# Two weight roundings per layer go from GpSimd to ScalarE, and their splits one attention step earlier

## The diff under test

The rounding of the two chunks leaves GpSimd's program and enters ScalarE's. ScalarE does it at the end of attention steps 12 and 13 in layer 0 (6 and 5 from the end) and at the end of steps 4 and 6 in layer 1 (6 and 4 from the end). `lead` is the function that ScalarE uses for other chunks already: it waits for TensorE's last use of the buffer and for the chunk's DMA, then copies. The four remainder halves on VectorE start one step earlier: steps 13 to 16 instead of 14 to 17 in layer 0, and 5 to 8 instead of 6 to 9 in layer 1.

```diff
+OUT_LEAD = ((-6, -5), (-6, -4))
 END_SPIN = 15
-OUT_SPLIT = -4
+OUT_SPLIT = -5
...
+                    if n - attention_steps(l) in OUT_LEAD[l]:
+                        lead(("out", l, OUT_LEAD[l].index(n - attention_steps(l))))
                     if l and n in (SHIFT_STEP, SHIFT_STEP + 1):
...
             def split_half(chunk, half):
                 n, c = slot_of[chunk], split_of[chunk]
-                dve.wait_ge(*pool_done.at(("lead", chunk)))
+                dve.wait_ge(*act_done.at(("lead", chunk)))
...
-                for i in range(2):
-                    chunk = ("out", l, i)
-                    n, c = slot_of[chunk], split_of[chunk]
-                    pool.wait_ge(*pe_done.at(last_product(split_chunks[c - SPLIT])))
-                    pool.wait_ge(sem_slot[n % RING], 16 * (n // RING + 1))
-                    g.tensor_copy(w_hi[:, c % SPLIT], chunk_view(chunk)).then_inc(*pool_done.tick(("lead", chunk)))
```

## What the kernel has to compute

```python
px = split_cols(hx @ w_in[l])
m_x, m_c = mlstm_mixer(px[0:5], pc[0:5], b_gates[l], g_mlstm[l], not last)
d_x, d_c = diff_attention(px[5], px[6], px[7], pc[5], pc[6], pc[7], lam, lam_init, g_subln[l], not last)
c_x = conv_mixer(px[8], w_dw[l], b_dw[l], g_conv_ln[l], b_conv_ln[l])
x = x + mod_x[2] * (jnp.concatenate([m_x, d_x, c_x], axis=-1) @ w_out[l])
...
def attend(q, k, v):
    s = jnp.einsum('bhcqd,bhckd->bhcqk', q, k, preferred_element_type=F32) * scale
    p = jax.nn.softmax(s, axis=-1)
    a = p[:, :, 0] - lam * p[:, :, 1]
    return jnp.einsum('bhqk,bhkv->bhqv', a, v.astype(F32))
```

## Where the time went without the edit

| what | value |
|---|---|
| time, median of 3 | 1410.77 us (1409.49 to 1411.48) |
| the profiled execution's own time | 1410.77 us |
| its span | 1409.0 us |
| PE busy | 1368.2 us, 97% |
| DVE busy | 967.2 us, 69% |
| ACT busy | 621.1 us, 44% |
| POOL busy | 195.7 us, 14% |
| chain that ended last | PE 89%, DVE 5%, DMA 3%, ACT 2%, issue 1% |
| granted TensorE clock | 0.992 |

### Profiler output for the unedited kernel

The page is one execution under the profiler, slowest core; times in us unless marked ns, Lnnn a source line. Parts: engine busy times, 40 slices in busy tenths (PEclk is TensorE's granted clock), DMA queues, the critical chain, the costliest instruction groups (busy, mean ns, idle before and its releaser), DMA issues.

```text
span 1409.0 us, 20777 instructions
## 1 busy us (share of the span) xinstructions
PE 1368.2 (97%) x7860; PEld 1133.5 (80%) x7860; DVE 967.2 (69%) x1449; ACT 621.1 (44%) x989; POOL 195.7 (14%) x140
## 2 busy tenths in 40 slices
PE   6999999999999999999999989999999999999996
PEld 4778788678788888888889889688888888888885
DVE  3756886664634443353549697759898898898895
ACT  3434234552501100010015443656767777777774
POOL 0039990010000000000001990100000000000000
PEclk9999999999999999999999999999999999999998
DMA  9344553542322322222334222339977977977930
GB/s 396 140 191 180 180 180 119 215 176 90 120 90 90 113 97 90 90 100 88 112 119 166 90 90 90 120 113 426 397 295 308 368 297 304 368 297 310 351 142 30
DMA packets 30738, 265.51 MB, mean 188 GB/s; under 512 B 3408, under 2 KB 3536, under 8 KB 4944
## 3 DMA queue, kind: packets, MB, share of 16 engines
q1 hardware_dynamic: 30672, 264.58, 49.6%
HBM read 263.52 MB, written 1.05 MB: 188 GB/s over the span
## 4 chain that ended last, share of the span: by engine, by line
PE 89%; DVE 5%; DMA 3%; ACT 2%; issue 1%; SPq 0%; DVEq 0%; ACTq 0%
PE ps L551 40%; PE ps L1075 18%; PE ps L1095 9%; PE ps L900 5%; PE ps L573 3%; PE ps L1039 2%; PE ps L741 2%; DMA sb_arena<-mod 2%; PE ps L780 2%; PE ps L799 1%; PE ps L558 1%; PE ps L706 1%; PE ps L600 1%; PE ps L790 1%; PE ps L1083 1%
## 5 line engine op out<-in xcount | busy, mean ns | idle before, releaser
L551 PE MATMUL ps<-sb_h_hi,sb_w_hi 128*128 128x512 f32 (+1 forms) x640 | 242.0, 378 | 3.5 <-DVE sb_h_lo L1660 2.4
L551 PE MATMUL ps<-sb_h_hi,sb_w_lo 128*128 128x512 f32 (+1 forms) x640 | 240.0, 375 | 0.0
L551 PE MATMUL ps<-sb_h_lo,sb_w_hi 128*128 128x512 f32 (+1 forms) x640 | 239.7, 375 | 0.0
L551 PEld LDWEIGHTS ps<-sb_h_hi,sb_w_hi 128*128 128x128 f32 x640 | 121.3, 189 | 29.1 <-DVE sb_h_lo L1660 2.8
L1075 PE MATMUL ps<-sb_egu_lo,sb_h_lo 128*128 128x512 f32 (+1 forms) x384 | 144.4, 376 | 0.0
L551 PEld LDWEIGHTS ps<-sb_h_hi,sb_w_lo 128*128 128x128 f32 x640 | 121.1, 189 | 21.7
L551 PEld LDWEIGHTS ps<-sb_h_lo,sb_w_hi 128*128 128x128 f32 x640 | 121.4, 190 | 20.8
L1659 DVE CAST sb_w_hi<-sb_arena 128x2048 fp32r<-128x2048 f32 (+1 forms) x37 | 44.2, 1195 | 131.1 <-PE ps L551 118.0
L2189 DVE TENSOR_TENSOR sb_ew_lo<-sb_arena,sb_ew_hi 128x1024 fp32r<-128x1024 f32 x88 | 106.9, 1215 | 12.8 <-ACT sb_ew_hi L1491 12.8
L2180 DVE TENSOR_TENSOR sb_egu_lo<-sb_arena,sb_con_r 128x1024 fp32r<-128x1024 f32 x96 | 113.4, 1213 | 1.2 <-ACT sb_con_r L1480 0.8
L2323 POOL TENSOR_SCALAR sb_arena<-sb_arena,sb_small 128x512 f32<-128x512 f32 (+1 forms) x60 | 106.7, 1779 | 5.9
(11 more groups left out here) (348 smaller groups left out, 2997.5 us busy)
## 6 DMA issues: line engine op xcount, KB each, us to landing
sb_arena<-experts SPq DMA_DIRECT2D x89, 1536.0 KB, 8.7
sb_arena<-mod SPq DMA_DIRECT2D x48, 1024.0 KB, 5.1
sb_arena<-in SPq DMA_DIRECT2D x24, 1024.0 KB, 5.5
sb_arena<-gate SPq DMA_DIRECT2D x11, 1024.0 KB, 4.8
sb_arena<-up SPq DMA_DIRECT2D x11, 1024.0 KB, 4.8
sb_arena<-out SPq DMA_DIRECT2D x8, 1024.0 KB, 6.7
sb_arena<-down SPq DMA_DIRECT2D x8, 1024.0 KB, 4.8
sb_arena<-down SPq DMA_DIRECT2D x4, 768.0 KB, 4.1
```

The source lines that it names most:

```text
L551: ins = pe.matmul(o, left[a], right[b], start=(k == first and n == 0), stop=(k == final and n == len(PRODUCTS) - 1))
```

## A guess before measuring

TensorE, 97% busy, was taken to wait at each attention's end on a relay through VectorE and ScalarE. Layer 0's 2.3 us plus layer 1's 1.9 us gave 4.2 us on 1410.8, so 1415.0 us, range 1411.8 to 1417.8.

## On the chip

The edit cost 0.70% of the run time.

| | before | changed |
|---|---|---|
| time, median of 4 | 1410.13 us (1409.20 to 1411.48) | 1420.27 us (1417.28 to 1422.37) |
| ratio, 95% interval | | 1.0070 [1.0056, 1.0084] |
| the profiled execution's own time, span | 1410.77 us, 1409.0 us | 1417.35 us, 1415.6 us |
| PE, DVE, ACT, POOL busy | 1368.2, 967.2, 621.1, 195.7 us | 1368.8, 966.9, 628.5, 188.2 us |

The change made the kernel 10.1 us slower. I had predicted 1415.0 us, within 1411.8 to 1417.8. The work is the same in amount: 7.4 us went from GpSimd to ScalarE, and TensorE's busy time grew by 0.6 us in the profiled execution. What grew is what TensorE waits for.

A forecast was written before the change was run, and what follows sets the result against it.

The forecast's parts named there:

- The direction, and the engine that pays: End of both attentions: casts leave GpSimd, which nobody waits for; ScalarE's copies lengthen the chain; slower by over 0.2%, chance 0.70.
- moves by about 2.3 us: Layer 0, end of attention: TensorE's turn at 305.12, directly after the last combine, comes about 2.3 us later.
- again delays exponentials: Layer 0, second copy on ScalarE: it delays exponentials once more; no size of its own was given.
- mostly absorbed: Layer 1: ScalarE's short waits mostly absorb the first copy; the second, ahead of exponentials on the chain, costs 1.9 us.
- The other side that I named: Both layers: first half in VectorE's 5.36 us idle, copies hidden, 2 x 1.14 us saved, 1408.5 us; over 0.2% faster: 0.08.

## Afterwards

### Why the prediction was wrong

A few terms first. A unit is one head with one block of 128 queries; attention takes a new unit in each step and works on several at once. For each unit VectorE finds the extremes of the scores, ScalarE makes the exponentials, VectorE combines two maps of them, and TensorE turns the result and multiplies it with the values (the values product). The copies are the rounded copies of two weight chunks per layer that the change gives to ScalarE; the remainder halves are what VectorE makes from them.

**The main cause.** The change made the kernel 10.1 us slower (1410.13 to 1420.27 us) because ScalarE's four copies of 1.9 us stand ahead of exponentials late in each attention (three directly, one with a copy of 0.6 us between), where TensorE needs those exponentials at once to get PSUM banks back. The profiled execution has 6.8 us of this. TensorE's clock falls behind the new waits and adds to it. With the same work on ScalarE, but in its idle times (layer 1's two copies behind the exponentials of the first step and ahead of a modulation row in the third), the kernel took 1410.52 us against 1410.44 us for the kernel before: the place costs, not the work. That was shown for layer 1's copies; layer 0's were not tried elsewhere. With the copies where the change puts them and the remainder halves put back to their old steps, it took 1421.94 us: the halves are not the cause.

**The direction, and the engine that pays: right.** I said that GpSimd's casts cost nobody anything, that ScalarE's copies would be paid in the hand-over between the engines, and that the output projection, which fills TensorE, would not give it back. The traces agree: GpSimd lost 7.5 us of busy time without effect, the loss arises inside the two attentions, and from the projection of layer 1 to the end the profiled execution took 488.1 us before and 488.1 us after.

**Layer 0, "moves by about 2.3 us": wrong, the term was sized for one copy.** I followed the data: extremes, exponentials, combine, turn. By that road the first copy delays the next extremes by 2.2 us, and the second, though I wrote that it "again delays exponentials", got no term in the sum. The extremes did start 2.2 us late (7.72 us after the start of the last modulation matmuls, against 5.52 us before). But this is not what the loss hung on: with the halves put back they started after 5.52 us again, and the values product of unit 12 was as late as with the change. TensorE doesn't only wait for its data. Its turn and its values product each reopen a bank that held scores of a later unit, and those are free once ScalarE has made their exponentials. So each copy holds up TensorE directly, at a place of its own: 1.65 us at the turn of unit 12 and 1.98 us at the values product of unit 12. Up to that product layer 0's attention is 3.59 us longer, in the changed kernel, in the one with the halves put back and in the one with the change in layer 0 alone. With only the first copy on ScalarE in each layer the kernel took 1413.77 us, and this way was 1.99 us longer, or 2.73 us up to the projection. That is near the 2.3 us that I had for the first copy, but partly by luck, since its longest wait, 1.65 us, is the bank's; the second copy adds 1.60 us. The trace of the kernel before already showed the road: TensorE's values product of unit 12 waited 0.4 us for ScalarE's exponentials, which it doesn't read.

The Trainium skill ("Perfetto Trace Analysis", Matmuls) advises to rotate independent matmul groups through PSUM banks, so that the draining of one overlaps the matmuls of the next. This trace agrees, and shows where the overlap ends: with seven banks in rotation and four opened in a step, a group comes back to a bank of the step before, and a drain that is 1.9 us late is seen at once.

**Layer 1, 1.9 us with the first copy "mostly absorbed": wrong in the second half.** The second copy cost 1.81 us up to the turn of unit 6, as I had it. The first cost 1.38 us and was not absorbed, by the same road: the turn of unit 4 reopens the bank of unit 5's scores and waits 0.99 us for its exponentials. Together 3.19 us.

**The clock: not in the sum at all.** I put it at nothing, without a reason. In the changed kernel, behind the two waits of layer 0 (1.65 and 1.98 us, with TensorE busy for 3.30 of the 5 us from 295 and for 2.91 of the 5 us from 300), TensorE's granted clock fell to its lower level: it was 0.69 from 305 to 310 us. With the change in layer 0 alone, which took 1417.53 us, it was 0.50 there, and with the same waits the way from the values product of unit 12 to the projection took 12.60 us instead of 11.11 us: 1.5 us for the longer time at the lower clock. The same shows in layer 1, between the kernel before and the one with the copies in idle times: from the turn of unit 6 to the projection 7.93 us at a clock of 1.00 and 9.34 us with 0.68 in one stretch, with the same waits. With only the first copies on ScalarE the clock stayed at 1.00 in both attentions.

What the clock costs in the changed kernel isn't separated as cleanly. The ways behind the waits are 0.91 us longer in layer 0 and 0.92 us in layer 1, but they also change at a clock of 1.00: in layer 0 the way took 10.20 us before, 10.94 us with only the first copies, and 9.36 us with the waits filled by matmuls of no use, where it began 1.38 us later; and layer 1 has a further new wait of 1.19 us at its last values product. The filled kernel took 1420.39 us, as long as the changed one, since the filling outlasted the waits. So no time shows what the clock alone would give back.

The Trainium skill ("TensorE: Matmul & The Clock Gate", What's actually happening) states that the gate puts the clock at one of two levels, 1.2 or 2.4 GHz. The rows agree: with the change in layer 0 alone four matmuls took 2.05 us that took 1.03 to 1.11 us in the kernel before, and the granted clock was 0.50 in a whole stretch.

**The sum, as the runs give it.** Prediction: 2.3 + 1.9 = 4.2 us. Measured in the traces: 3.59 + 3.19 = 6.8 us up to the last matmul that waits for a bank, plus what the ways behind grew by with the clock at its lower level, 0.91 to 2.57 us in layer 0 (three kernels) and 0.92 us in layer 1 of the changed kernel, which is 8.6 to 10.3 us in the two attentions. The profiled execution had 8.6 us of it and was 2.0 us quicker elsewhere, so that its span grew by 6.6 us only; the median of the timed ones grew by 10.1 us. That the timed ones were longer at the lower clock is likely: of 19 executions of the changed kernel the three quickest (1415.66 to 1417.35 us, the profiled one among them) have the highest mean granted clock, 0.991 or 0.992, and the others 0.987 to 0.990. There are no timelines of them that would show it. The change in layer 0 alone took 7.8 us more than the kernel before, where its trace has 6.0 us more in layer 0's attention; of the other 1.8 us, 1.1 us are there because the profiled execution of the kernel before was itself 1.1 us above the median that the 7.8 us are counted from, and the rest is less than executions of one kernel differ among themselves.

**The other side that I named** (the first half in VectorE's idle time, saving 2 x 1.14 us) didn't come. The kernel before with only the halves moved takes the first half in idle time, as described, and took 1410.35 us against 1409.69 us (ratio 1.0013 [1.0000, 1.0025]): layer 0's attention was as long as before, and layer 1's 0.47 us longer. The halves had stood on the chain, but taking one off it saved nothing.

What wasn't tried: other rotations of the banks. That the waits are those of reopened banks rests on the order in which the program opens them and on data that had been ready long before: for 7.0 us at the turn of unit 12, 4.3 us at the values product of unit 12, 2.1 us at layer 1's turn of unit 4 and 2.2 us at its turn of unit 6.

### What to carry to other kernels

An engine that is 44% busy over a kernel can have no slack at all in one stretch. Before moving work to it, look at what stands right behind the chosen place in its program, who waits for that, and put the work where the engine's own idle time in that stretch is about as long: idle times of 1.97 and 1.70 us took copies of 1.9 us for nothing (1410.52 us against 1410.44 us), and a place with no idle time cost 1.4 to 2.0 us for each copy.

When following a delay, follow the buffers too: a wait in the trace for an operation whose result the waiting one doesn't read is a bank or buffer that comes free, and it is a second road for the same delay. Price new waits of TensorE twice, once as time and once as the clock that may fall behind them.

### What the runs showed of the hardware

In layer 0 a wait of 1.65 us and one of 1.98 us (2.16 us in one trace), with matmuls between and around them, were followed by a stretch at the lower clock in all three traces that had both (granted clock 0.69, 0.50 and 0.50 in 305 to 310 us). In the one trace with the first of them and then only waits of 0.7 us and less, the clock stayed at 1.00. The time at the lower clock differed between two kernels with the same waits, and with it the way from the values product to the projection, 11.11 and 12.60 us.

The same waits don't always have the same clock behind them. In layer 1 the waits of the kernel before (1.7 and 0.8 us) are in three traces: behind the first the granted clock was 1.00 in two of them and 0.68 in one. A single wait of 2.45 us, with only the remainder halves moved, was followed by 1.00.
